# A mixture-of-experts layer: the residual put into PSUM ahead of the first expert, and freed SBUF words used once as an eleventh piece of the weight ring

### What is the reference?

```python
h = h + jnp.concatenate([o_ret, o_fox], axis=-1) @ w_out[l]
h = h + moe(rms_norm(h, norm_ffn_g[l]), w_router[l], b_router[l],
            w_exp_in[l], b_exp_in[l], w_exp_out[l], b_exp_out[l])
return rms_norm(h, norm_final_g)
...
def moe(x, w_router, b_router, w1, b1, w2, b2):
    logits = xs @ w_router + b_router
    top_val, top_idx = lax.top_k(logits, TOP_K)
    gates = jax.nn.softmax(top_val, axis=-1)
    ...
    h = xb @ w1[e] + b1[e]                      # w1[e]: 1024 x 2048
    y = clamped_swiglu(h) @ w2[e] + b2[e]       # w2[e]: 1024 x 1024
    # each token's output is the gated sum of its four experts' y
```

### Which lines change?

The four residual matmuls go ahead of the first expert, behind the second tile's logits, where 28 small matmuls stood; they start the banks, and all combines add to them. After that `acc` is free. It takes row tile 0 of the third expert's first weights, and row tile 1 goes into `spare` (which holds several small tables and results until then), `last_actT` and `y`: together an eleventh piece of 2 MiB (2.1 MB). It is loaded once and not filled again. The third, fourth and fifth expert's row tiles thus stand two places further on in the ring, and the sixth expert is back in a slot of its own. The first expert's results are combined one row tile later, since `y` holds weights until then.

```diff
-    "hT": (0, 2048), "rest": (0, 1024), "u_parts": (2048, 3072), "u": (5120, 2048), "bias_rows": (7168, 1536),
+    "hT": (0, 2048), "rest0": (0, 512), "rest1": (1024, 512), "u_parts": (2048, 3072), "u": (5120, 2048), "bias_rows": (7168, 1536),
...
+THIRD_STARTS = (0, 1, 2, 3, 4, 6)
+ROW_PARTS = 3
 W2_LOADS, W2_ROWS = 2, 4
 
 
...
+        spare = sb("spare", [P, 2 * NW])
+        w_rt = spare[:, 0:KC * EXPERTS].rearrange("p (k e) -> p k e", k=KC)
+        partial = spare[:, 256:256 + P]
+        w_z = spare[:, 384:384 + KC * FOX_HEADS].rearrange("p (k h) -> p k h", k=KC)
+        g_rows = spare[0:2 * KC, 448:448 + P]
+        b_rt = spare[:, 576:576 + EXPERTS]
+        logits = spare[:, 608:608 + TT * EXPERTS].rearrange("p (t e) -> p t e", t=TT)
...
+        row_parts = [(slice(0, 2 * NW), spare[:, :]), (slice(2 * NW, 3 * NW), last_actT_words), (slice(3 * NW, 4 * NW), y)]
+
+        def third_row(k, n):
+
+            if k == 0:
+                return acc[:, n // 2, (n % 2) * NW:(n % 2 + 1) * NW]
+            if k == 1:
+                return (spare[:, 0:NW], spare[:, NW:2 * NW], last_actT_words, y)[n]
+            return w1[0][:, k - 2, n * NW:(n + 1) * NW]
+
+        def fourth_row(k, n):
+
+            if k < 2:
+                return w1[0][:, KC - 2 + k, n * NW:(n + 1) * NW]
+            return w1[1][:, k - 2, n * NW:(n + 1) * NW]
+
+        def fifth_row(k, n):
+
+            if k < 2:
+                return w1[1][:, KC - 2 + k, n * NW:(n + 1) * NW]
+            return w1[0][:, k - 2, n * NW:(n + 1) * NW]
...
-            def load_w1_quarter(x, slot, q, landed):
+            def load_w1_quarter(x, slot, q, landed, at=None):
+                at = q if at is None else at
                 j, half = divmod(q, 2)
                 rows = slice(j * W1_ROWS * P, (j + 1) * W1_ROWS * P)
-                sp.dma_start(w1[slot][:, 2 * q:2 * q + 2, :],
+                sp.dma_start(w1[slot][:, 2 * at:2 * at + 2, :],
                              w_exp_in[0, x, rows, :].rearrange("(p b) n -> p b n", b=W1_ROWS)[:, 2 * half:2 * half + 2, :]) \
                     .then_inc(landed[q], 16)
...
+                if isinstance(r, int):
+                    sp.wait_ge(picked_ready, 1)
+                for cols, to in row_parts:
+                    sp.dma_start(to, w_exp_in[0, 2, 1:W1_ROWS * P:W1_ROWS, cols]).then_inc(w1_third_in[1], 16)
+                if isinstance(r, int):
+                    sp.wait_ge(residual_added, 1)
+                    sp.wait_ge(late_u_ready, 2)
+                sp.dma_start(acc[:, :, :], w_exp_in[0, 2, 0:W1_ROWS * P:W1_ROWS, :].rearrange("p (t d) -> p t d", t=TT)) \
+                    .then_inc(w1_third_in[0], 16)
                 for n in range(2):
                     if n == 0:
                         sp.wait_ge(first_tile_used, r + 1)
                     else:
                         sp.wait_ge(w1_used, 3 * i0 + 1)
-                    sp.dma_start(w1[0][:, n, :], w_exp_in[0, 2, n:W1_ROWS * P:W1_ROWS, :]).then_inc(w1_third_in[n], 16)
+                    sp.dma_start(w1[0][:, n, :], w_exp_in[0, 2, 2 + n:W1_ROWS * P:W1_ROWS, :]).then_inc(w1_third_in[2 + n], 16)
+                for q in range(2, 4):
+                    sp.wait_ge(w1_used, 3 * i0 + q)
+                    load_w1_quarter(2, 0, q, w1_third_in[2:], q - 1)
+                sp.wait_ge(h_ready[1], i0 + 1)
+                load_w1_quarter(3, 0, 0, w1_fourth_in, 3)
+                for q in range(1, 4):
+                    sp.wait_ge(w1_used, 3 * (i0 + 1) + q)
+                    load_w1_quarter(3, 1, q, w1_fourth_in, q - 1)
+                sp.wait_ge(h_ready[1], i0 + 2)
+                load_w1_quarter(4, 1, 0, w1_fifth_in, 3)
+                reload_w2(i0 + 1, 1)
                 for q in range(1, 4):
                     if q < 3:
-                        sp.wait_ge(w1_used, 3 * i0 + q + 1)
+                        sp.wait_ge(w1_used, 3 * (i0 + 2) + q + 1)
                     else:
-                        sp.wait_ge(h_ready[1], i0 + 1)
-                    load_w1_quarter(2, 0, q, w1_third_in[1:])
-                reload_w1(i0 + 3, 3, 1)
-                with sp.Fori(0, (CAUGHT_UP - 1) // 2) as pair:
-                    e = 2 * pair + 1
+                        sp.wait_ge(h_ready[1], i0 + 3)
+                    load_w1_quarter(4, 0, q, w1_fifth_in, q - 1)
+                reload_w2(i0 + 2, 2)
+                for q in range(4):
+                    if q < 2:
+                        sp.wait_ge(w1_used, 3 * (i0 + 3) + q + 2)
+                    elif q == 2:
+                        sp.wait_ge(h_ready[1], i0 + 4)
+                    else:
+                        sp.wait_ge(w1_used, 3 * (i0 + 4) + 1)
+                    load_w1_quarter(5, 1, q, w1_sixth_in)
...
+                reload_w2(i0 + 3, 3)
+                sp.wait_ge(w1_used, 3 * (i0 + 4) + 3)
+                load_w1(6, 0, 0)
+                sp.wait_ge(h_ready[1], i0 + 5)
+                load_w1(6, 0, 1)
+                reload_w2(i0 + 4, 4)
+                reload_w1(i0 + 7, 7, 1)
+                with sp.Fori(0, (CAUGHT_UP - 5) // 2) as pair:
+                    e = 2 * pair + 5
...
-            stay_awake(28)
+            pe.wait_ge(freed["dve"], drained("hT12"))
+            for t, n in ((0, 0), (0, 1), (1, 1), (1, 0)):
+                if (t, n) == (1, 0):
+                    pe.wait_ge(freed["dve"], drained("logits1"))
+                ins = mm(psum[:, SUMS[t] + n, :], ident, acc[:, t, HALVES[n]], start=True, stop=True)
+            ins.then_inc(residual_added, 1)
...
-            def add_residual():
-
-                for t in range(TT):
-                    for n, cols in enumerate(HALVES):
-                        mm(psum[:, SUMS[t] + n, :], ident, acc[:, t, cols], start=False, stop=True, skip_group_check=True)
...
+                        pe.wait_ge(landed[starts.index(k)], 16 * times * (ROW_PARTS if row is third_row and k == 1 else 1))
...
+                            weights = row(k, 2 * n + half) if row else w1[slot][:, k, cols]
...
+                    if k == (2 if row is third_row else 1) and added is not None:
                         pe.wait_ge(y_ready, added + 1)
                         pe.wait_ge(cab_ready, added + 1)
                         for t in range(TT):
-                            combine(t, first=first)
+                            combine(t)
...
+                first_layer(i0 + 2, 0, w1_third_in, r + 1, THIRD_STARTS, added=i0, turned=i0 + 1, row=third_row)
                 output_bias(i0 + 1)
                 second_layer(i0 + 1, w2, w2_in, seconds + 2)
-                if isinstance(r, int):
-                    add_residual()
-                with pe.Fori(0, EXPERTS // 2 - 3) as pair:
-                    e = 2 * pair + 2
+                first_layer(i0 + 3, 1, w1_fourth_in, r + 1, added=i0 + 1, turned=i0 + 2, row=fourth_row)
+                output_bias(i0 + 2)
+                second_layer(i0 + 2, w2, w2_in, seconds + 3)
+                first_layer(i0 + 4, 0, w1_fifth_in, r + 1, added=i0 + 2, turned=i0 + 3, row=fifth_row)
+                output_bias(i0 + 3)
+                second_layer(i0 + 3, w2, w2_in, seconds + 4)
+                first_layer(i0 + 5, 1, w1_sixth_in, r + 1, added=i0 + 3, turned=i0 + 4)
+                output_bias(i0 + 4)
+                second_layer(i0 + 4, w2, w2_in, seconds + 5)
+                first_layer(i0 + 6, 0, w1_in[0], evens + 2, added=i0 + 4, turned=i0 + 5)
+                output_bias(i0 + 5)
+                second_layer(i0 + 5, w2, w2_in, seconds + 6)
+                with pe.Fori(0, EXPERTS // 2 - 5) as pair:
+                    e = 2 * pair + 6
...
+                eng.wait_ge(w1_used, 3 * (i0 + 2) + 1)
                 read_y(i0)
```

More of the change, by code:

```diff
@@ L164 @@
 CAUGHT_UP = 9
-THIRD_STARTS = (0, 1, 2, 4, 6)
+THIRD_STARTS = (0, 1, 2, 3, 4, 6)
+ROW_PARTS = 3
 W2_LOADS, W2_ROWS = 2, 4
@@ L181, in build @@
         acc = sb("acc", [P, TT, DM])
-        w_z = sb("w_z", [P, KC, FOX_HEADS])
-        g_rows = sb("g_rows", [2 * KC, P])
+        spare = sb("spare", [P, 2 * NW])
[5 more added lines that the diff above has]
+        logits = spare[:, 608:608 + TT * EXPERTS].rearrange("p (t e) -> p t e", t=TT)
         g_cols = sb("g_cols", [P, 2 * KC])
@@ L189, in build @@
         b_fox = sb("b_fox", [FOX_HEADS, 1])
-        w_rt = sb("w_rt", [P, KC, EXPERTS])
-        b_rt = sb("b_rt", [P, EXPERTS])
         ss = sb("ss", [P, 2 * TT + 1])
@@ L203, in build @@
         root_sqrt = sb("root_sqrt", [P, 14])
-        partial = sb("partial", [P, P])
-        logits = sb("logits", [P, TT, EXPERTS])
         top_v = sb("top_v", [P, TT, 8])
@@ L270, in build @@
         early_rest = [part_area[:, 1 + n, 1, :] for n in range(2)]
-        late_rest = [area("rest")[:, n * NW:(n + 1) * NW] for n in range(2)]
+        late_rest = [area("rest0"), area("rest1")]
         squares = part_area[:, 0, 1, :]
@@ L282, in build @@
         actT, cab = area("actT", 4, P), area("cab", TT, P)
+        last_actT_words = area("last_actT")
```

(34 more changed lines are left out.)

### Where does the old version spend its time?

The page is one execution under the profiler, slowest core; times in us unless marked ns, Lnnn a source line. Parts: engine busy times, 40 slices in busy tenths (PEclk is TensorE's granted clock), DMA queues, the critical chain, the costliest instruction groups (busy, mean ns, idle before and its releaser), DMA issues.

```text
span 1080.2 us, 14156 instructions
## 1 busy us (share of the span) xinstructions
PE 1026.9 (95%) x6013; PEld 430.7 (40%) x6013; DVE 223.1 (21%) x536; ACT 121.4 (11%) x231; POOL 12.9 (1%) x25
## 2 busy tenths in 40 slices
PE   9999999999999999999999999999999999999995
PEld 7865554333333333333333333333333333333331
DVE  3354343111111111111111111111111111111111
ACT  1123141000000000000000000000000000000011
POOL 0120000000000000000000000000000000000000
PEclk9999999999999999999999999999999999999998
DMA  9942697999999999999999999999999999999994
GB/s 347 377 121 116 274 408 308 386 431 431 433 431 431 428 430 436 428 407 422 431 434 433 428 427 430 431 430 430 431 431 428 439 432 427 428 427 427 428 422 184
DMA packets 33320, 427.33 MB, mean 396 GB/s; under 512 B 5392, under 2 KB 5840, under 8 KB 15024
## 3 DMA queue, kind: packets, MB, share of 16 engines
q1 hardware_dynamic: 32512, 425.19, 93.2%
q0 software_dynamic: 624, 1.73, 0.6%
q10 hardware_dynamic: 160, 0.07, 0.0%
HBM read 425.90 MB, written 1.05 MB: 395 GB/s over the span
## 4 chain that ended last, share of the span: by engine, by line
PE 62%; DMA 35%; DVE 1%; issue 1%; SPq 1%; ACT 0%; DVEq 0%
PE psum L898 25%; DMA ring<-in_w_exp_in 23%; PE psum L973 14%; DMA ring<-in_w_exp_out 12%; PE psum L618 5%; PE psum L613 4%; PE psum L877 3%; PE psum L868 3%; PE psum L759 3%; PE psum L938 1%; PE psum L918 1%; PE psum L946 1%; PE psum L604 1%; DMA g_rows<-in_norm_ffn_g 0%; PE psum L957 0%
## 5 line engine op out<-in xcount | busy, mean ns | idle before, releaser
L898 PE MATMUL psum<-ring,state 128*64 128x512 f32 x2048 | 488.2, 609 | 27.2 <-DMA ring<-in_w_exp_in 25.3
L898 PEld LDWEIGHTS psum<-ring,state 128*64 128x64 f32 x2048 | 139.2, 138 | 279.1 <-issue 251.5
L973 PE MATMUL psum<-ring,state 128*64 128x512 f32 x1024 | 227.1, 593 | 10.2 <-DMA ring<-in_w_exp_out 10.2
L1503 DVE TENSOR_TENSOR state<-psum,g_perm 128x512 f32<-128x512 f32 x32 | 22.1, 691 | 628.0 <-PE psum L868 628.0
L1052 ACT ACTIVATE state<-psum 128x512 f32<-128x512 f32 (+1 forms) x104 | 55.0, 529 | 792.7 <-PE psum L938 297.5
L973 PEld LDWEIGHTS psum<-ring,state 128*64 128x64 f32 x1024 | 72.0, 137 | 153.6 <-issue 132.5
L877 PE MATMUL psum<-state 64*128 64x512 f32 x256 | 63.6, 615 | 0.7 <-ACT state L1052 0.7
L868 PEld LDWEIGHTS psum<-sel,state 128*128 128x128 bf16 x1536 | 53.8, 118 | 26.1 <-issue 25.1
L868 PE MATMUL psum<-sel,state 128*128 128x64 bf16 x1536 | 57.4, 198 | 0.7 <-DVE sel L1497 0.4
L618 PE MATMUL psum<-ring 128*128 128x256 f32 x256 | 56.2, 380 | 0.5 <-DVE ring L1264 0.5
L618 PEld LDWEIGHTS psum<-ring 128*128 128x128 f32 x256 | 48.3, 190 | 7.9 <-issue 0.9
(11 more groups left out here) (201 smaller groups left out, 342.9 us busy)
## 6 DMA issues: line engine op xcount, KB each, us to landing
ring<-in_w_exp_in SPq DMA_DIRECT2D x56, 4096.0 KB, 28.0
ring<-in_w_exp_out SPq DMA_DIRECT2D x60, 2048.0 KB, 20.1
ring<-in_w_exp_in SPq DMA_DIRECT2D x15, 2048.0 KB, 30.8
ring<-in_w_in SPq DMA_DIRECT2D x6, 2048.0 KB, 16.1
ring<-in_w_exp_out SPq DMA_DIRECT2D x8, 1024.0 KB, 26.4
ring<-in_w_out SPq DMA_DIRECT2D x2, 2048.0 KB, 11.5
ring<-in_w_in SPq DMA_DIRECT2D x4, 512.0 KB, 6.9
ring<-in_w_exp_in SPq DMA_DIRECT2D x2, 1024.0 KB, 6.1
```

The lines of the kernel that those rows point to most:

```text
L898: ins = mm(psum[half * 64:half * 64 + 64, H0 + n, :], xT[:, slot, k, :], w1[slot][:, k, cols], start=(k == 0), stop=(k == KC - 1))
L973: ins = mm(psum[half * 64:half * 64 + 64, at, :], lhs, weights[:, k, half * NW:(half + 1) * NW], start=False, stop=(k == KC - 1))
L1503: v.tensor_tensor(xT[:, buf, :, :], psum[:, TURNED, :].rearrange("p (k s) -> p k s", k=KC), g_perm[:, :].rearrange("p (k a) -> p k a", a=1 ...
```

### What were the times without the change?

| | |
|---|---|
| time, median of 3 runs | 1084.34 us (1082.5 to 1084.5) |
| time of the profiled execution | 1082.32 us |
| its span | 1080.2 us |
| PE busy | 1026.9 us (95%) |
| DVE, ACT busy | 223.1 us, 121.4 us |
| DMA moved | 427.33 MB, mean 396 GB/s |
| GB/s of slices 5 to 8 (108 to 216 us) | 274 408 308 386 |
| GB/s of slices 9 to 12 (216 to 324 us) | 431 431 433 431 |
| chain that ended last | PE 62%, DMA 35% |
| PE waits for first-layer weights | 25.3 us in 15 waits |
| PE waits for second-layer weights | 10.2 us in 10 waits |

### What was predicted before the run?

From about 205 us to the end the expert weight stream was taken to bound the kernel. Of 4.9 us gained by the extra piece 1.4 us survive: 1084.3 - 1.4 = 1082.9 us, between 1080.6 and 1085.0 us.

### Faster or slower?

Run time stayed within half a per cent, up by 0.16%.

| | before | changed |
|---|---|---|
| time, median of 20 runs each | 1082.99 us (1081.5 to 1086.13) | 1084.9 us (1083.7 to 1086.57) |
| ratio to before, 95% interval | | 1.0016 (1.0009 to 1.0023) |
| span of the profiled execution | 1080.2 us | 1081.8 us |
| fourth and last store of the result issued | 1075.73 us | 1075.09 us |

The forecast was 1.4 us faster; the kernel became 1.9 us slower. The last row shows where to look: in the profiled execution the changed kernel issues its last store 0.6 us earlier than before and still ends 1.6 us later.

A forecast was written before the change was run, and what follows sets the result against it.

The forecast's parts named there:

- the sum: From weight stream to kernel end: later releases come 3 us ahead or more, so 1084.3 - 1.4 = 1082.9 us.
- The strongest way to slower: Start of the experts: without 28 wake-up matmuls TensorE slips 3 us instead of 0.6, giving 1086.8 us; slower had 0.11.
- The loads fit into the dry stretch: Weight stream, 161.3 to 168.5 us: the 2.1 MB eleventh piece, 4.9 us at 431 GB/s, fits the 7 us gap.
- Most is given back at the wait for the fifth expert's second row tile: Sixth expert's last first-weights quarter waits for that tile, done at 264.2 us, flows from 265.5 us; most of 4.9 us lost.
- what survives: Same quarter of the sixth expert's first weights: flows from 265.5 us instead of 266.9 us, a gain of 1.4 us.

### Why was the prediction wrong?

**What set the outcome.** The kernel is 1.9 us slower (ratio 1.0016, 1.0009 to 1.0023) because of SyncE's last jump, 1079 us into the run and behind all the work. The change writes out SyncE's loads for five experts, and it does so twice, since the same function also builds the code for later rounds, which these inputs never need. SyncE's program grew from 270 to 334 instructions, and the jump over the later rounds has to wait for an 8,192-byte load of instructions: 2.43 us from the jump to the next instruction, 0.45 us before. Two runs show it as cause. With 64 never-executed instructions added there and nothing else, the kernel before took 1085.5 us against 1083.6 us (1.0019, 1.0008 to 1.0031), with a jump of 2.46 us. With part of the jumped-over code cut from the changed kernel (its program then has 255 instructions) it took 1082.7 us (0.9995, 0.9986 to 1.0003), with a jump of 0.44 us. The Trainium skill, page "Runtime: NRT & Kernel Launch", section "Instruction fetch mechanics", states that a taken branch to a target outside the two blocks at hand forces a fetch before execution goes on; the trace agrees, with a load between the jump and the next instruction and 2.0 us for it. The same section of the Trainium skill gives blocks of 16 KiB; measured here, the load behind SyncE's jump was of 8,192 bytes, and loads of 16,384 bytes stand only on another queue. Where exactly between 270 and 334 instructions the step lies was not tried, nor whether it goes by the length of the program or by where in it the jump lands: the changed kernel and the one with 64 instructions added are both 334 long.

**The failed step: the sum had no term behind the last weights.** The prediction took the end of the weight stream for the end of the kernel and carried every gain over unchanged. What it put at nothing was SyncE's way from the last store to the end of the program, and that grew by 2.0 us. Together with the other miss below, a gain near 0 us where 1.4 us was forecast, this turns 1.4 us faster into about 2 us slower; 1.9 us was measured. The last store was issued 0.6 us earlier in the profiled execution, but that is one execution of each: in the changed kernel with its jumped-over code cut, which runs the same work, it was issued at 1075.68 us, as good as the 1075.73 us of before. The strongest way to slower that it named, a late start of TensorE, was another and did not happen: TensorE began the experts 0.46 us later, where 0.6 us was forecast and 3 us would have been needed.

**The loads fit into the dry stretch.** The extra piece of 2.1 MB was to flow while the weight stream otherwise stands still, from 161.3 to 168.5 us. This held. At 170 us the stream was 1.9 MB ahead of before. It even grew to 3 MB at 205 us, which was not forecast: the fourth expert's weights are released by quarters now, and the stream has no thin stretch from 188 to 194 us, where before it fell to between 262 and 287 GB/s.

**Most is given back at the wait for the fifth expert's second row tile.** The extra piece is not refilled, so the last quarter of the sixth expert's first-layer weights has to wait until TensorE has used that row tile. The mechanism held, within 0.7 us. That row tile was forecast to be done at 264.2 us and was at 263.83 us; the quarter was forecast to flow from 265.5 us, and its first data moved at 264.8 us (at full rate, by the bytes of the window, from about 265.3 us). The stream lost 4.2 us there, and the lead went from 2.5 MB at 250 us to 0.0 MB at 270 us. With two experts' combines cut from 512 to 64 columns, so that TensorE reached that point 2.4 us earlier, the changed kernel kept a lead of 0.9 to 1.4 MB as far as 1010 us and took 1082.3 us against 1083.6 us of before (0.9991, 0.9980 to 1.0001), in spite of a last jump of 2.45 us. The same kind of saving, 5 us of TensorE by narrow combines and no residual matmuls, bought nothing in the kernel before (0.9997, 0.9989 to 1.0006).

**The mis-sized term: what survives.** The gain was to be the time by which that quarter flows earlier than before. The prediction put the same quarter of the kernel before at 266.9 us, counting back 73 us of transfers and 1 us of landing from a wait that ended at 340.9 us, and got 1.4 us of gain. The bytes moved from 150 to 270 us are equal in both kernels, 46.2 MB, so the quarter flowed from about 265.3 us at full rate before too, and the gain was near nothing: the wait for the same load ends at 340.92 us before and at 340.97 us after. The bytes are the better witness. They came to 46.2 MB in the kernel before with 64 unreached instructions and to 46.3 MB in the changed kernel with its jumped-over code cut, while the waits there ended at 341.95 and 341.35 us: a single wait moves by 1 us from one execution to the next. What lay between the transfers at full rate and the end of the wait, beyond 73 us at 431 GB/s, was 340.9 - 265.3 - 73.0 = 2.6 us, not 1 us. A difference of 1.4 us can't be taken from a count over 75 us; the sum of the windows up to the place itself gives it directly.

**What stays open.** Without the slow jump the ratio of the changed kernel to before is 0.9995 (0.9986 to 1.0003), anything from 1.5 us faster to 0.3 us slower. By the times alone even the forecast gain of 1.4 us is not excluded; that it was near nothing rests on the bytes of the traces.

### What carries over to other kernels?

A buffer that is filled once and not again gives a loader a lead only until the ring is back in its old order; look for the release at which it must be back, and ask whether the consumer is ahead of it there. Code that is never executed is not free: an engine that must jump over it late in the program can wait about 2 us for its instructions, as SyncE did here, so for each engine on the path of the end compare the length of the program before and after, and keep rarely used rounds short or out of the jump's way. When work ends earlier and the span ends later, read what stands behind the last store before anything else.

### What did the hardware show that was not expected?

From the end of SyncE's last jump to the next instruction it took 0.44 to 0.45 us in the three kernels whose program has 255 or 270 instructions, and 2.43 to 2.46 us in the three with 334, without a value between (one profiled execution each). A load of instructions starts behind the jump in all six, after 1.00 to 1.01 us in the fast ones, where nothing waits for it any more, and after 0.88 to 0.90 us in the slow ones, which have one load more. In the changed kernel that load takes 0.47 us, and the next instruction starts 1.08 us after its end. From the issue of a weight load on an idle queue to its first packet it took 0.94 us in the kernel before (167.18 to 168.12 us) and 0.95 us in the changed one (263.88 to 264.83 us); the windows reach full rate about 0.5 us later.
